# One matmul turns the one-hot block and fetches its slot gates; output weights loaded step by step; expert norms by column halves

### What is the reference?

```python
SEQ, D_MODEL, DEPTH = 256, 1024, 2
N_EXPERTS, TOP_K, D_EXPERT, ROUTED_SCALE = 64, 8, 256, 2.5
...
def moe(h, w_router, e_bias, w_gate, w_up, w_down, ws_gate, ws_up, ws_down):
    ...
    _, eidx = lax.top_k(choice, TOP_K)
    gate = jnp.take_along_axis(scores, eidx, axis=-1)
    gate = gate / jnp.sum(gate, axis=-1, keepdims=True) * ROUTED_SCALE
    routed = grouped_experts(tok, eidx, gate, w_gate, w_up, w_down)
    return (routed + swiglu(tok, ws_gate, ws_up, ws_down)).reshape(bsz, seq, d)

def reference(x, ...):
    h = x
    for layer in range(DEPTH):      # layer 0: dsa_mixer, layer 1: dilated_mixer
        ...
        h = layer_norm(DN_ALPHA * h + mix, ln_g[layer, 0], ln_b[layer, 0])
        ff = moe(h, ...)
        h = layer_norm(DN_ALPHA * h + ff, ln_g[layer, 1], ln_b[layer, 1])
    return h
```

### Which lines change?

`gate_parts` becomes a view of the right half of a new tile `turn_with`, whose left half holds the identity. One matmul for each token block then gives both the turned block and the slot gates, at full bank width. The first mixer's four output-weight loads are issued one by one, behind the query loads of the last four steps. The norms behind the experts wait for each half of the columns (`y_first`, `y_ready`); in layer 1 the centering and gain become two scalar-tensor-tensor passes a half; in layer 0 ScalarE writes `xTh` directly, VectorE rebuilds the full values for `xTl`, and the projection waits for each of its eight chunks.

```diff
+        turn_with = sb("ident_and_gates", [P, TC, SEQ], F32R)
+        gate_parts = turn_with[:, :, P:SEQ].rearrange("p a (e s) -> p a e s", s=2)
...
                     def sparse():
                         def picks(p):
-                            for a in range(TC):
-                                pe.transpose(R0[:, a * P:a * P + P], pick[:, p.qb, a, p.b * P:p.b * P + P].bitcast(F32), ident[:, :])
                             pe.wait_ge(sm["gates"], 1)
                             for a in range(TC):
-                                last = pe.matmul(psum[:, 6, SEQ:SEQ + 4], pick[:, p.qb, a, p.b * P:p.b * P + P],
-                                                 gate_parts[:, a, 2 * p.n:2 * p.n + 2, :].rearrange("p e s -> p (e s)"),
-                                                 start=(a == 0), stop=(a == TC - 1))
+                                last = pe.matmul(R0[:, a * SEQ:(a + 1) * SEQ], pick[:, p.qb, a, p.b * P:p.b * P + P], turn_with[:, a, :],
+                                                 start=True, stop=True)
                             last.then_inc(sm["ptmm"], 1)
...
-                                dve.tensor_reduce(gsl[half(x), p.b:p.b + 1], psum[half(x), 6, SEQ + 2 * x:SEQ + 2 * x + 2], AX.X, ALU.add)\
+                                at = P + 4 * p.n + 2 * x
+                                dve.tensor_reduce(gsl[half(x), p.b:p.b + 1],
+                                                  psum[half(x), 6, :].rearrange("p (a c) -> p a c", a=TC)[:, :, at:at + 2], AX.XY, ALU.add)\
                                    .then_inc(sm["gsl"], 1)
...
                     load_first(sp, pr_done)
-                    for u in range(4):
-                        sp.dma_start(wo[:, u, :, :], wo_view(u)).then_inc(wo_in[u], 16)
-                    load_loop(sp, pr_done, stt_done)
+                    for j in range(4, STEPS):
+                        load_step(sp, pr_done, j)
+                        if j >= STEPS - 4:
+                            u = j - (STEPS - 4)
+                            sp.dma_start(wo[:, u, :, :], wo_view(u)).then_inc(wo_in[u], 16)
...
             def residual(self, dve, a):
-                dve.wait_ge(self.y_ready, a + 1)
-                for n in range(2):
-                    sums = self.next_step(dve.scalar_tensor_tensor(
+                for n, ready in enumerate((self.y_first, self.y_ready)):
+                    dve.wait_ge(ready, a + 1)
+                    summed = self.next_step(dve.scalar_tensor_tensor(
                         out=h[:, a, n * 512:n * 512 + 512], in0=h[:, a, n * 512:n * 512 + 512], scalar=DN_ALPHA,
                         in1=psum[:, 2 * a + n, :], op0=ALU.mult, op1=ALU.add))
-                for n in range(2):
-                    dve.wait_ge(self.step, sums - 1 + n)
+                    dve.wait_ge(self.step, summed)
                     stats = self.next_step(dve.bn_stats(ln_stats[:, a, n, :], h[:, a, n * 512:n * 512 + 512]))
...
+            def shift_and_gain(self, dve, a):
+                dve.wait_ge(self.ln_in, 32)
+                for n in range(2):
+                    part = h[:, a, n * 512:n * 512 + 512]
+                    shifted = self.next_step(dve.scalar_tensor_tensor(out=part, in0=part, scalar=ln_mv[:, a, 0:1],
+                                                                      in1=self.gb[:, 0, n * 512:n * 512 + 512],
+                                                                      op0=ALU.subtract, op1=ALU.mult))
+                dve.wait_ge(self.sq_done, a + 1)
+                root = self.next_step(dve.reciprocal(ln_rstd[:, a:a + 1], ln_rstd[:, a:a + 1]))
+                dve.wait_ge(self.step, root)
+                for n in range(2):
+                    part = h[:, a, n * 512:n * 512 + 512]
+                    dve.scalar_tensor_tensor(out=part, in0=part, scalar=ln_rstd[:, a:a + 1], in1=self.gb[:, 1, n * 512:n * 512 + 512],
+                                             op0=ALU.mult, op1=ALU.add).then_inc(self.ln_done, 1)
+
             def columns_low(self, dve, a):
                 for q in range(2):
-                    dve.wait_ge(self.xh_done, 2 * a + q + 1)
+                    dve.wait_ge(self.xh_done, 4 * (2 * a + q + 1))
+                    for k in range(4):
+                        at = 4 * q + k
+                        full = self.next_step(dve.tensor_scalar(self.xF[:, at, a * P:a * P + P], psum[:, 4 + 2 * a + q, k * P:k * P + P],
+                                                                ln_cols[:, 0, at:at + 1], ln_cols[:, 1, at:at + 1], ALU.mult, ALU.add))
+                    dve.wait_ge(self.step, full)
...
             def act(self, act):
...
-                            act.activation(self.xF[:, at, a * P:a * P + P], psum[:, 4 + 2 * a + q, k * P:k * P + P], ACT.Identity,
-                                           scale=ln_cols[:, 0, at:at + 1], bias=ln_cols[:, 1, at:at + 1]).then_inc(self.xf_done, 1)
-                        act.wait_ge(self.xf_done, 4 * (2 * a + q + 1))
-                        act.activation(xTh[:, 4 * q:4 * q + 4, a * P:a * P + P], self.xF[:, 4 * q:4 * q + 4, a * P:a * P + P], ACT.Copy)\
-                           .then_inc(self.xh_done, 1)
+                            act.activation(xTh[:, at, a * P:a * P + P], psum[:, 4 + 2 * a + q, k * P:k * P + P], ACT.Identity,
+                                           scale=ln_cols[:, 0, at:at + 1], bias=ln_cols[:, 1, at:at + 1]).then_inc(self.xh_done, 1)
...
             # projection of the next mixer
             for k in range(KC):
+                if n == 0 and i >= 6 and step == 0:
+                    pe.wait_ge(xh_in, KC * (i - 6) + k + 1)
```

More of the change, by code:

```diff
@@ L36 @@
 SLOT_PAIRS = 3
-ROUTE_AT = 14336
+ROUTE_AT = 13312
 def wait(eng, sem, value):
@@ L83, in build @@
         gate_of = sb("gate_of", [P, TC, N_EXPERTS])
-        gate_parts = sb("gate_parts", [P, TC, N_EXPERTS, 2], F32R)
         slot_of = sb("slot_of", [P, TC, N_EXPERTS])
+        turn_with = sb("ident_and_gates", [P, TC, SEQ], F32R)
+        gate_parts = turn_with[:, :, P:SEQ].rearrange("p a (e s) -> p a e s", s=2)
         slot_no = sb("slot_no", [P, SLOTS])
@@ L165, in attention, with attention_phase @@
             spent[:] = made
-        def attention_phase(sem, old, tag, G, scale, pieces, project, load_first, load_loop, load_after, bias_ready, bias_of,
+        def attention_phase(sem, old, tag, G, scale, pieces, project, load_first, load_step, load_after, bias_ready, bias_of,
                       q_of, k_of, v_of, evac_piece, o_step, o_chunks, wo_view, wo_units, ar, far,
@@ L510, in piece @@
                         for step, (w, x) in enumerate(((w_hi[:, part, :], xTh), (low, xTh), (w_hi[:, part, :], xTl))):
-                            if n == 0 and i >= 6:
-                                pe.wait_ge(xl_in if step == 2 else xh_in, 2 * (i - 5))
-                                if step == 2 and turned:
+                            if n == 0 and i >= 6 and step == 2:
+                                pe.wait_ge(xl_in, 2 * (i - 5))
+                                if turned:
                                     turned()
@@ L777, in __init__ @@
                 self.tag, self.rows, self.final, self.gb, self.xF, self.act_first = tag, rows, final, gb, xF, act_first
-                self.y_ready, self.ln_in = sem(tag + "y_ready"), sem(tag + "ln_in")
+                self.y_first, self.y_ready, self.ln_in = sem(tag + "y_first"), sem(tag + "y_ready"), sem(tag + "ln_in")
                 self.eps_done, self.sq_done, self.step = sem(tag + "eps"), sem(tag + "sqrt"), sem(tag + "vector_step")
@@ L784, in __init__ @@
                 else:
-                    self.tr_done, self.xf_done = sem(tag + "tr"), sem(tag + "xf")
+                    self.tr_done = sem(tag + "tr")
                     self.xh_done, self.xl_done = sem(tag + "xh"), sem(tag + "xl")
@@ L797, in sp @@
                 for a in range(TC):
-                    sp.wait_ge(self.ln_done, a + 1)
-                    sp.dma_start(out[0, a * P:(a + 1) * P, :], h[:, a, :]).then_inc(self.out_done, 16)
-                sp.wait_ge(self.out_done, 16 * TC)
+                    for n in range(2):
+                        sp.wait_ge(self.ln_done, 2 * a + n + 1)
+                        sp.dma_start(out[0, a * P:(a + 1) * P, n * 512:n * 512 + 512], h[:, a, n * 512:n * 512 + 512])\
+                          .then_inc(self.out_done, 16)
+                sp.wait_ge(self.out_done, 32 * TC)
             def pool(self, pool):
@@ L833, in gain @@
                 dve.wait_ge(self.cn_done, a + 1)
-                if not self.final:
-                    dve.wait_ge(self.tr_done, 2 * a + 2)
+                dve.wait_ge(self.tr_done, 2 * a + 2)
                 gained = self.next_step(dve.tensor_tensor(h[:, a, :], h[:, a, :], self.gb[:, 0, :], ALU.mult))
@@ L847, in dve @@
                 self.residual(dve, 0)
-                self.center(dve, 0)
                 if self.final:
-                    self.gain(dve, 0)
```

(33 more changed lines are left out.)

### What does the profiler show before the change?

The page is one execution under the profiler, slowest core; times in us unless marked ns, Lnnn a source line. Parts: engine busy times, 40 slices in busy tenths (PEclk is TensorE's granted clock), DMA queues, the critical chain, the costliest instruction groups (busy, mean ns, idle before and its releaser), DMA issues. The chain is left out here.

```text
span 1563.0 us, 20762 instructions
## 1 busy us (share of the span) xinstructions
PE 1494.2 (96%) x8404; PEld 936.9 (60%) x8404; DVE 557.8 (36%) x1059; ACT 479.4 (31%) x914; POOL 18.5 (1%) x21
## 2 busy tenths in 40 slices
PE   8888899999999999996999999999999999999995
PEld 7787655454554545545889999864454454554542
DVE  4655541222222222236454555452222222222215
ACT  3445332222222222224545455442122121221221
POOL 0210000000000000000000000000000000000000
PEclk9999989999999999998999999999999999999998
DMA  6355388999999999994777774367999999999990
GB/s 233 124 204 204 118 340 318 418 418 419 418 419 419 419 420 418 419 365 113 276 170 165 185 191 113 138 284 307 406 419 420 419 419 419 417 419 419 419 401 33
DMA packets 86207, 494.09 MB, mean 316 GB/s; under 512 B 9595, under 2 KB 26555, under 8 KB 31580
## 3 DMA queue, kind: packets, MB, share of 16 engines
q1 hardware_dynamic: 86108, 492.70, 81.5%
HBM read 491.52 MB, written 1.15 MB: 315 GB/s over the span
## 5 line engine op out<-in xcount | busy, mean ns | idle before, releaser
L1544 PE MATMUL psum<-ring,m_X 128*64 128x512 f32 x2048 | 453.6, 595 | 0.0
L1544 PEld LDWEIGHTS psum<-ring,m_X 128*64 128x64 f32 x2048 | 141.4, 137 | 256.8 <-issue 255.8
L1564 PE MATMUL psum<-ring,m_s_s_hid 128*64 128x512 f32 x1024 | 230.7, 592 | 2.0 <-issue 2.0
L1421 DVE SCALAR_TENSOR_TENSOR m_s_s_act<-m_s_s_sig,m_s_slot_gate,psum 128x256 f32<-128x256 f32 x64 | 30.8, 481 | 402.5 <-ACT m_s_s_sig L1331 402.5
L1564 PEld LDWEIGHTS psum<-ring,m_s_s_hid 128*64 128x64 f32 x1024 | 73.9, 137 | 147.1 <-issue 147.1
L1331 ACT ACTIVATE m_s_s_sig<-psum 128x256 f32<-128x256 f32 x64 | 24.6, 384 | 402.6 <-PE psum L1544 402.6
L1437 DVE TENSOR_TENSOR m_s_y_lo<-psum,m_y_hi 128x512 fp32r<-128x512 f32 x128 | 88.5, 692 | 157.7 <-ACT m_y_hi L1350 157.7
L1350 ACT ACTIVATE m_y_hi<-psum 128x512 fp32r<-128x512 f32 x128 | 76.4, 598 | 154.4 <-PE psum L1564 154.4
L1393 DVE TENSOR_SCALAR m_X<-psum,row_cols 128x256 f32<-128x256 f32 x128 | 63.7, 539 | 166.3 <-PE psum L1515 166.3
L1572 PE MATMUL psum<-m_y_hi,m_s_pickT 128*128 128x512 f32 x256 | 108.5, 424 | 2.7 <-DVE m_s_y_lo L1437 2.7
L1515 PE MATMUL psum<-m_s_pick,xh 128*128 128x256 f32 x512 | 105.9, 288 | 0.0
(11 more groups left out here) (244 smaller groups left out, 1711.1 us busy)
## 6 DMA issues: line engine op xcount, KB each, us to landing
ring<-in_moe_w_gate SPq DMA_DIRECT2D x128, 1024.0 KB, 13.6
ring<-in_moe_w_up SPq DMA_DIRECT2D x128, 1024.0 KB, 15.6
ring<-in_moe_w_down SPq DMA_DIRECT2D x128, 1024.0 KB, 9.9
raw<-in_b_w_in_parts SPq DMA_DIRECT2D x24, 1536.0 KB, 10.2
raw<-in_a_w_q SPq DMA_DIRECT2D x8, 1024.0 KB, 5.9
a_wo<-in_a_w_o SPq DMA_DIRECT2D x8, 1024.0 KB, 6.8
b_bias<-bias_lines SPq DMA_DIRECT2D x16, 384.0 KB, 10.4
b_wo<-in_b_w_o SPq DMA_DIRECT2D x4, 1024.0 KB, 12.7
```

The lines of the kernel that those rows point to most:

```text
L1421: dve.scalar_tensor_tensor(out=av[:, :], in0=sig[:, :], scalar=gsl[:, p.b:p.b + 1], in1=psum[:, 4 + p.b, D_EXPERT:], op0=ALU.mult, op1=ALU ...
L1544: last = pe.matmul(psum[half(x), 4 + p.b, :].rearrange("p (i f) -> p i f", i=2), X[:, p.qb, k, 2 * p.b + x, :], ring[:, at:at + 2, k * D_E ...
L1564: last = pe.matmul(psum[half(x), 6 + m, :], hid[:, j, half(x)], down_weights(p.slot, x, j, m), start=(j == 0), stop=(j == 1))
```

### How long did it take before?

| what | value |
|---|---|
| median of 3 runs | 1562.32 us (1560.21 to 1562.7) |
| profiled execution, its own time | 1564.62 us |
| span of that execution in the trace | 1563.0 us |
| TensorE busy | 1494.2 us, 96% of the span |
| VectorE busy | 557.8 us, 36% |
| ScalarE busy | 479.4 us, 31% |
| mean granted TensorE clock | 0.981 of full speed |
| moved by DMA | 494.09 MB, mean 316 GB/s |
| `ring<-in_moe_w_gate`, `_up`, `_down`, median from issue to landing | 13.6, 15.6 and 9.9 us |
| `a_wo<-in_a_w_o`, 1 MB each, median to landing | 6.8 us |

### What did the forecast say?

The prediction took the order of work on TensorE as the expert stages' bound. Its terms, 11 + 2.8 + 3.5 + 0.5 = 17.8 us, led from 1562.3 to 1544.5 us, between 1539 and 1552 us.

### What happened to the run time?

Faster: a run takes 1.4% less time than it did.

The changed kernel takes 1540.02 us (median of four runs, 1539.15 to 1540.68) against 1561.45 us before (1560.21 to 1562.7): ratio 0.9862, 95% interval 0.9845 to 0.9879, or 21.4 us less. The prediction said 1544.5 us within 1539 to 1552 us. The profiled execution took 1540.68 us, with a span of 1539.0 us. The profiled execution of before was some 3 us slower than its kernel's median, so the two traces differ by 24 us; so times are taken from the runs, and the traces are read for where the time goes.

The account below looks back on a forecast made before the run.

Parts of the forecast that it names:

- The bound of the expert stages: Expert stages: the order of work on TensorE bounds them, not the weight stream, since TensorE waits for no weights.
- The strongest rival: Expert stages: the 419 GB/s weight stream sets the pair's period, experts save nothing; 1563 us; same 0.04, slower 0.02.
- The ring of weight slots: Expert stages: DMA may fall behind by some 6 us a layer over 32 pairs, less than the ring's spare time.
- The saving of a pair: Expert pair on TensorE: 0.19 us at most, 0.17 us counted; 64 pairs give 11 us.
- The failed step: Expert pair on TensorE: two new matmuls need about 0.24 us, as four ahead start 0.12 us each.
- The output weights: First mixer: spreading the output-weight loads gives 0.5 us, since no wait on TensorE there names a query load.
- The norms: Behind the experts: 2.8 us saved behind layer 1 and some 3.5 us behind layer 0.
- early half columns: Norm behind layer 1: the early first half brings 0.8 us.
- fewer passes: Norm behind layer 1: two passes in place of three, one under the root, about 0.9 us for each token block.
- direct writes of `xTh`: Behind layer 0: with chunked waits they give back some 3.5 us of the projection's 3.55 us wait, despite more VectorE work.

### Why the prediction's range held, and which of its terms were wrong

**Three parts of about equal weight make the outcome.** Undone one at a time, the order of the loads in the first mixer costs 6.84 us (1546.86 us), the one matmul in place of four 6.87 us (1546.89 us) and the norms behind the experts 7.86 us (1547.88 us), each against 1540.02 us. The sum, 21.6 us, is the measured gain of 21.4 us within its scatter, so the parts hardly interact. The forecast was 17.8 us. Its direction was right, but two of its terms were badly sized: 11 us was counted for the matmuls and 0.5 us for the loads. That the time still fell into the range, at its lower end, is in part luck, since these misses of some -4 and +6 us offset each other.

Part of the gain comes with TensorE's clock. The mean granted clock was 0.979 to 0.983 in the seven runs of the kernel before that stood beside the experiments, and 0.985 to 0.988 in the four of the changed kernel. Some 0.005 more over 1,550 us are 8 us of full clock, an estimate of the most that it can have given, spread over the three parts. No run holds the clock fixed.

**The bound of the expert stages: right.** The forecast took the order of work on TensorE for the bound, though the weight stream ran at 419 GB/s with a DMA share of 1.01. After the change the stream still reads 419 GB/s, a pair's period fell from 15.01 to 14.91 us, the landings came 1.2 to 2.0 us later (the gate weights 15.5 us in place of 13.6 us), and TensorE met no gap. The strongest rival, that the stream sets the period, falls. The ring of weight slots absorbed the lag over 32 pairs; it was still growing, as the gate weights landed after 12.2 us at the start of layer 0 (loads from 225 to 300 us) and after 17.2 us at its end (600 to 690 us), where the kernel before had 11.4 and 15.6 us.

**The saving of a pair: 0.10 us where 0.17 us was counted.** The failed step was that the two new matmuls, which turn the one-hot block and fetch its slot gates, need 0.24 us, since matmuls just ahead of them start 0.12 us apart. From the first of them to the first gate product it took 0.41 us. The four small ones had taken 0.43 us over the same step, so hardly anything was saved there. Most of the saving shows just ahead, where the first new matmul starts 0.16 us behind the first turn of the hidden values and the first small one had started 0.25 us behind it. With the four small matmuls put back alone the period was 15.01 us again; 64 pairs at 0.10 us are 6.4 of the 6.87 us that this cost.

The 0.41 us are two nearly equal parts. The new matmuls start 0.20 us apart, and that part follows their width: with the width varied by pair it was 0.15 us at 144 columns and 0.20 us at 252, about 0.5 ns a column. From the second one to the gate product it is another 0.21 us, which hardly follows the width: it was 0.20 us at 144 columns, 0.21 us at 252, and 0.18 us already with the 4 columns of before. What sets it stays open. The weight load of the gate product starts together with its matmul (both at 252.01 us at the boundary read), while a load inside the stream starts 0.12 us ahead of its matmul (251.08 and 251.20 us); that may be the reason, and no run shows it.

The Trainium skill ("TensorE: Matmul & The Clock Gate", Back-to-back issue gap) says that in a stream of weight loads and matmuls the spacing is set by both. Inside the stream the trace agrees in kind: the starts are 0.12 us apart at 128 and at 256 columns alike, each matmul with a weight load of its own.

**The output weights: 6.8 us where 0.5 us was counted. This is the largest miss.** The forecast argued that no wait of TensorE in the first mixer names a query load. That was true, and no evidence: TensorE's wait of 5.29 us named ScalarE's eviction of the turned probabilities. ScalarE had itself waited 6.91 us for the query load, in the split just before that eviction, and it took the two in order. The load took 12 us from issue to use (76.63 to 88.62), because four output-weight loads of 1 MB had been issued just ahead of it. Of the 5.6 MB issued on the queue from 67.13 us on, 2.6 MB had moved by 76.63; the other 3.0 MB are some 7 us at the 420 GB/s that followed, an estimate. With the output weights put behind the query loads, the load was used after 5.1 us, and in the first mixer no wait of TensorE names an output weight. With the old order alone put back, ScalarE's wait returned as 7.04 us, TensorE's as 5.43 us, and the time rose by 6.84 us. What it rose beyond the wait fits the clock: after the 5.43 us in which TensorE stood still, the granted clock was 0.50 (1.2 of 2.4 GHz) from 90 to 96 us, where the changed kernel had 1.00.

On the queue the Trainium skill ("DMA: Bandwidth & Descriptors", Queues, rings and completion order) says that each DMA engine consumes the descriptors of a ring in order; by that rule a load that is needed soon stands behind bulk issued earlier, and the 12 us against 5.1 us agree.

**The norms: 7.9 us where 6.3 us was counted.** The forecast was that early half columns, fewer passes and direct writes of `xTh`, the high part of the normed rows, shorten both ends. That held in the main, and the terms were too small. In layer 0 the projection of the next mixer no longer waits 3.55 us for the copied `xTh`: it starts 0.61 us after ScalarE's first write and runs along with the other seven. The stretch from the last combine (the last sum into the token rows) to the next layer's first gate product shrank by 5.0 us (forecast 3.5 us). The forecast left out that the second token block had waited for its `xTh` too, 2.46 us, and that the first turn of the normed rows comes earlier (a wait of 3.30 us in place of 3.90 us). VectorE's added multiplications gave part of this back: TensorE now waits 1.78 us for VectorE's rows of the second block, where it had no wait before. VectorE worked on them and on the low parts without a break from 709.90 to 713.99 us, and centred the second block behind that. Together these four are 4.8 of the 5.0 us.

In layer 1 the last stretch shrank by 3.2 us. The forecast said 2.8 us, but its own parts, 0.8 us and twice 0.9 us, add up to 2.6 us. Against the last combine VectorE starts 1.0 us earlier, and it works 1.5 us less (11.9 us in place of 13.5 us). The other 0.7 us were in no term: from VectorE's end to the end of the span it takes 2.4 us in place of 3.1 us. The changed kernel also stores the output by column halves, which may be the reason and was not tried apart.

### What carries over to other kernels?

Follow a wait back past the first engine it names: an engine that works in order passes on the wait of the instruction ahead of it, and a load can cost TensorE 5 us without being named in any of TensorE's waits. On a shared queue, issue what is needed last behind what is needed next. Count a stop of TensorE at more than its length where the granted clock falls behind it. Before a matmul is folded into a wider one, read the steps at its own place, from the instruction ahead to the one behind: a distance from inside the stream (here 0.12 us) did not hold next to the gate product, where it was 0.20 us.

### What was not expected of the hardware?

In the stream, matmuls of 128 and of 256 columns start at the same distance of 0.12 us. The two matmuls of 256 columns ahead of the gate product (64 columns of weights, type f32) start 0.20 us apart, and narrower ones closer, by about 0.5 ns a column; but from the last of them to the gate product it is 0.18 to 0.21 us from 4 to 256 columns. The weight stream gave 419 GB/s before and after. A pair's six blocks of 1,024 KB in 15.01 us are just that rate, and in 14.91 us they would be 422 GB/s; the difference shows in the landings alone, which grow along the layer.
